# A hybrid decoder block on eight cores: the first MLP product of two tiles moved into the last tile's attention, and TensorE's long tasks there split into halves

### What is the reference?

```python
def reference(x, positions, ...):
    h = rms_norm(x, ln_pre_mix)
    z = h @ w_in + b_in
    c_q, c_kv, k_r, fq, fk, fv, f_logit, ga_logit, gb_logit = split(z)
    # mixer A: 8 heads of latent attention (keys of 64 + 32 rotary), mixer B: 8 heads of forgetting attention (64)
    y_mla = merge_heads(causal_attention(q_mla, k_mla, v_mla)) @ w_o_mla
    y_fox = merge_heads(causal_attention(q_fox, k_fox, v_fox, log_f_cum)) @ w_o_fox
    merged = sigmoid(ga_logit) * y_mla + sigmoid(gb_logit) * y_fox
    x = x + rms_norm(merged @ w_out, ln_post_mix)
    h2 = rms_norm(x, ln_pre_mlp)
    u = h2 @ w_ff1                                  # 1024 -> 4096
    m = square(relu(u)) @ w_ff2                     # 4096 -> 1024
    return x + rms_norm(m, ln_post_mlp)
```

### What does the change do?

The first product of tiles 0 and 1 (FF1, 64 tasks) moves from the tail into the attention of tile 3, mixed with the posts of tiles 1 and 2. There VectorE evicts it with the relu, GpSimd squares it, and the result goes through a small tile ("ast") to DRAM (A); it is loaded back into aT, whose layout changes, while the tail works on the tile before. The tail's order becomes tiles 2, 0, 1, 3. Gates of tiles 3, 2 and 1 are all computed first and go through DRAM. Six kinds of TensorE tasks of eight matmuls are issued beside attention as two tasks of four. The y stream is spread over all of tile 3's attention and no longer over seven eighths of it. h2st has one buffer instead of two, and stat half its columns.

```diff
+LAST = (2, 0, 1, 3)
+
+HALVED = ("kproj", "vproj", "qfox", "gate", "W", "FF1")
...
+        if task[0] in HALVED and stream == "y" and not early[0]:
+            P.pe(cost / 2, "half", *task, stream=stream)
+            cost /= 2
...
-        if j == 3:
-            P.on("sp", 1000, "sg_st", oc)
-        if oc == 7 and j != 2:
-            P.on("sp", 0, "ho_ld", (j + 1) % 4)
+        if j:
+            P.on("sp", 1000, "sg_st", j, oc)
+            if oc == 7:
+                P.on("sp", 0, "ho_ld", j - 1)
...
     def post_steps(j):
-        if j < 3:
+        if j:
+            out = [(0.0, lambda oc=oc: P.on("sp", 0, "sg_ld", j, oc)) for oc in range(2)]
+            out += [(1.9, lambda oc=oc: Yp(j, oc)) for oc in range(8)]
+        else:
             out = [x for oc in range(8) for x in ((3.5, lambda oc=oc: gate(j, oc)), (1.9, lambda oc=oc: Yp(j, oc)))]
...
+    def FF1_out(j, oc):
+
+        y(1750, "FF1", j, oc)
+        P.on("dve", 250, "FF1_ev", j, oc)
+        P.on("pool", 1000, "sq", j, oc)
+        if oc % 2:
+            P.on("sp", 1200, "a_st", j, oc // 2)
+
+    def mixed(a, b):
+
+        total = [sum(c for c, _ in x) for x in (a, b)]
+        spent, at, out = [0.0, 0.0], [0, 0], []
+        while at[0] < len(a) or at[1] < len(b):
+            i = 0 if at[1] == len(b) or at[0] < len(a) and spent[0] * total[1] <= spent[1] * total[0] else 1
+            step = (a, b)[i][at[i]]
+            out.append(step)
+            spent[i] += step[0]
+            at[i] += 1
+        return out
+
...
+    ps = [(0.0, lambda: P.on("sp", 0, "ho_ld", 3))]
+    loads = [pool_now("wout_ld", i) for i in range(8)] + [pool_now("ff1_ld", i) for i in range(4)]
+    for j in (3, 2, 1):
+        for oc in range(8):
+            ps.append((3.5, lambda j=j, oc=oc: gate(j, oc)))
+            if oc % 2:
+                ps.append((0.0, loads.pop(0)))
     ps += ot_steps(0)
-    for j in range(3):
-        ps_j = post_steps(j)
-        ps_j = ps_j[:16] + (ot_steps(j + 1) if j < 2 else []) + ps_j[16:]
-        if j < 2:
-            for i in range(2):
-                ps_j.insert(6 + 6 * i, (0.0, pool_now("ff1_ld", 2 * j + i)))
-        else:
-            for i in range(4):
-                ps_j.insert(16 + i, (0.0, pool_now("ff1_ld", 4 + i)))
-        ps += ps_j
+    first = post_steps(0)
+    ps += first[:16] + [(0.0, pool_now("ff1_ld", 4 + i)) for i in range(4)] + ot_steps(1) + first[16:]
     ps.append((0.0, lambda: P.on("sp", 0, "h2_ld", 0)))
+    for j in (1, 2):
+        steps = post_steps(j)
+        steps = steps[:10] + (ot_steps(2) if j == 1 else []) + steps[10:]
+        head = 6 if j == 1 else 0
+        ps += steps[:head]
+        ps += mixed([(1.75, lambda j=j, oc=oc: FF1_out(j - 1, oc)) for oc in range(32)], steps[head:])
+        ps.append((0.0, lambda j=j: P.on("sp", 0, "h2_ld", j)))
     ot3 = ot_steps(3)
     xs3 = x_steps(3)
-    n_p = len(xs3) // 8
-    merge(xs3[:n_p * 7], ps, end=0.97)
-    for _, step in xs3[n_p * 7:]:
-        step()
+    merge(xs3, ps, end=1.0)
...
-    sf_ = [(1.75, lambda oc=oc: with_banks([2, 3, 4, 5], cnt_f, lambda: FF1(0, oc, "pool" if oc % 4 == 3 else "dve"))) for oc in range(32)]
+    sf_ = [(1.75, lambda oc=oc: with_banks([2, 3, 4, 5], cnt_f, lambda: FF1(2, oc, "pool" if oc % 4 == 3 else "dve"))) for oc in range(32)]
...
-    for j in range(4):
-        if j:
+    P.on("sp", 0, "h2_ld", 3)
+    for j in LAST:
+        if j == 3:
             for oc in range(32):
                 FF1(j, oc, "pool" if oc % 2 else "dve")
...
+            if j in (2, 0):
+                P.on("sp", 0, "a_ld", LAST[LAST.index(j) + 1], t)
...
             def mm8(out, lhsT, rhs, task):
-                for fc in range(8):
+                for fc in part:
                     i = e.matmul(out, lhsT=lhsT(fc), rhs=rhs(fc), start=(fc == 0), stop=(fc == 7))
-                i.then_inc(*signal(*task))
-
+                if 7 in part:
+                    i.then_inc(*signal(*task))
+
+            halves = {task for task in order["pe"] if task[0] == "half"}
             for task in order["pe"]:
                 pe.begin(task)
+                part = range(4, 8) if ("half",) + task in halves else range(8)
+                if task[0] == "half":
+                    task, part = task[1:], range(4)
...
+                    if j < 2:
+                        pe.wait_ge(*done("a_ld", j, t))
                     for kc in range(32):
-                        pe.wait_ge(*done("sq", j, kc))
+                        if j >= 2:
+                            pe.wait_ge(*done("sq", j, kc))
                         pe.wait_ge(*done("w2_ld", kc // 8 * 8 + 7))
-                        i = e.matmul(yf(*task), lhsT=aT[:, kc, t * 128:(t + 1) * 128], rhs=w2(kc)[:, hf * 512:(hf + 1) * 512], start=(kc == 0), stop=(kc == 31))
+                        i = e.matmul(yf(*task), lhsT=aT[:, t, kc, :], rhs=w2(kc)[:, hf * 512:(hf + 1) * 512], start=(kc == 0), stop=(kc == 31))
...
+                elif name == "FF1_ev":
+                    j, oc = ix
+                    dve.wait_ge(*done("FF1", j, oc))
+                    if 32 * j + oc >= 2:
+                        dve.wait_ge(*done("sq", *divmod(32 * j + oc - 2, 32)))
+                    e.tensor_scalar(out=rl[:, oc % 2, :], in0=yf("FF1", j, oc), scalar1=0.0, scalar2=None, op0=ALU.max).then_inc(*signal(*task))
...
-            if j:
-                eng.wait_ge(*done("FF2", j - 1, 3, 1))
-            else:
+            r4, u = rl[:, oc % 2, :].rearrange("p (t c) -> p t c", t=4), 16 * j + oc // 2
+            if j == 3:
+                eng.wait_ge(*done("FF2", 1, 3, 1))
+            elif j == 2:
                 for sem, value in final(*X_TASKS):
                     eng.wait_ge(sem, value)
-            e.tensor_tensor(out=aT[:, oc, :], in0=rl[:, oc % 2, :], in1=rl[:, oc % 2, :], op=ALU.mult).then_inc(*signal(*task))
+            elif u >= 2:
+                eng.wait_ge(*done("a_st", *divmod(u - 2, 16)))
+            dst = aT[:, :, oc, :] if j >= 2 else ast[:, u % 2, :, oc % 2, :]
+            e.tensor_tensor(out=dst, in0=r4, in1=r4, op=ALU.mult).then_inc(*signal(*task))
...
-                        pool.wait_ge(*done("gate", 2, 7, 1))
+                        pool.wait_ge(*done("gate", 0, 7, 1))
...
                     sp.wait_ge(*done("H2_st", j, 3))
-                    sp.wait_ge(*done("gate", 2, 7, 1))
+                    sp.wait_ge(*done("gate", 0, 7, 1))
...
+                elif name == "a_st":
+                    j, u = ix
+                    for oc in (2 * u, 2 * u + 1):
+                        sp.wait_ge(*done("sq", j, oc))
+                    e.dma_start(out=A[j].rearrange("p (t k c) -> p t k c", t=4, k=32)[:, :, 2 * u:2 * u + 2, :], in_=ast[:, u % 2]).then_inc(*signal(*task))
+                elif name == "a_ld":
+                    j, t = ix
+                    for u in (14, 15):
+                        sp.wait_ge(*done("a_st", j, u))
+                    sp.wait_ge(*done("FF2", LAST[LAST.index(j) - 1], t, 1))
+                    if 4 * j + t:
+                        sp.wait_ge(*done("a_ld", *prev4(j, t, 1)))
+                    e.dma_start(out=aT[:, t].rearrange("p k c -> p (k c)"), in_=A[j][:, t * 4096:(t + 1) * 4096]).then_inc(*signal(*task))
```

More of the change, by code:

```diff
@@ L36 @@
     "kr_st": lambda p: 0, "kfx_st": lambda p: p % 2, "qfx_st": lambda q: 0, "qf_st": lambda k, m: m % 2, "qm_st": lambda k, t: 0,
-    "sg_st": lambda oc: oc % 2, "kt_ld": lambda n: n % NKV, "vv_ld": lambda n: n % NVV, "q_ld": lambda n: n % NQ,
+    "sg_st": lambda j, oc: oc % 2, "kt_ld": lambda n: n % NKV, "vv_ld": lambda n: n % NVV, "q_ld": lambda n: n % NQ,
     "o_st": lambda v: v % 2, "ot_ld": lambda j, m: m,
-    "sg_ld": lambda oc: oc % 2, "xo_ld": lambda j, t: 0, "x1_st": lambda j, t: t % 2, "h2_ld": lambda j: 0, "H2_st": lambda j, t: t % 2,
+    "sg_ld": lambda j, oc: oc % 2, "xo_ld": lambda j, t: 0, "x1_st": lambda j, t: t % 2, "h2_ld": lambda j: 0, "H2_st": lambda j, t: 0,
     "w2_ld": lambda kc: kc // 8, "x1_ld": lambda j, t: t % 2, "out_st": lambda j, t: t % 2, "rope_ld": lambda k: k % 2,
     "wfk_ld": lambda m: m, "wfq_ld": lambda m: 0, "wg_ld": lambda g: g // 4, "wo_ld": lambda i: i // 4, "wout_ld": lambda kc: 0,
-    "ff1_ld": lambda kc: 0, "ff2_cast": lambda i: 0, "tab_st": lambda k: 0, "ho_st": lambda k: 0, "ho_ld": lambda j: 0,
+    "ff1_ld": lambda kc: 0, "ff2_cast": lambda i: 0, "tab_st": lambda k: 0, "ho_st": lambda k: 0, "ho_ld": lambda j: 0, "a_st": lambda j, u: u % 2, "a_ld": lambda j, t: 0,
 }
@@ L48 @@
     "setup_pool": ("identf", "onesm", "vones", "pads", "ones_rows", "ropetab"), "setup_dve": ("consts", "posf", "rope0", "colb_ev", "gbcA_ev"), "sines": ("sin0", "sin_tab"),
-    "emptied": ("tr_ev", "kproj_ev", "krotT_ev", "ukproj_ev", "uvproj_ev", "qfox_ev", "qfull_ev", "qT_ev", "h2T_ev"),
+    "emptied": ("tr_ev", "kproj_ev", "krotT_ev", "ukproj_ev", "uvproj_ev", "qfox_ev", "qfull_ev", "qT_ev", "h2T_ev", "FF1_ev"),
```

(110 more changed lines are left out.)

### What did one profiled run look like?

One profiled execution on the slowest core, in us unless ns is written; L12 is line 12 of the kernel. 1 busy time (PEld: TensorE's weight loads), 2 busy tenths in 40 slices (PEclk: granted clock), 3 DMA queues, 4 the chain that ended last, 5 costly groups with the idle time before them and its releaser, 6 DMA issues.

```text
span 2157.0 us, 50593 instructions; the slowest of 8 cores (2139.4 to 2157.0 us)
## 1 busy us (share of the span) xinstructions
PE 1942.9 (90%) x18327; PEld 1138.3 (53%) x18534; DVE 752.2 (35%) x1582; ACT 1327.9 (62%) x1896; POOL 361.2 (17%) x416
## 2 busy tenths in 40 slices
PE   4777987899999989899988998997988989999998
PEld 2444664466666656555655555554555434444443
DVE  5656655655555645001131215123100721011111
ACT  3444763477777767798899888885898221212131
POOL 8212210111011110001100111010000312222221
PEclk9999998999999999999999999997799989999999
DMA  6776874577757685834443445256321552020201
GB/s 146 209 214 171 204 198 137 141 197 187 185 142 175 164 184 140 220 115 125 125 140 111 126 123 163 84 124 169 95 85 43 153 199 79 20 79 20 78 1 59
DMA packets 150633, 287.42 MB, mean 133 GB/s; under 512 B 45084, under 2 KB 93111, under 8 KB 147192
## 3 DMA queue, kind: packets, MB, share of 16 engines
q1 hardware_dynamic: 140386, 253.70, 40.9%
q0 software_dynamic: 8800, 29.84, 8.7%
q10 hardware_dynamic: 1206, 0.63, 0.2%
HBM read 239.83 MB, written 82.51 MB: 149 GB/s over the span
## 4 chain that ended last, share of the span: by engine, by line
PE 66%; ACT 16%; issue 6%; DMA 5%; DVE 5%; SPq 1%; ACTq 0%; POOL 0%; DVEq 0%; another core or an unknown queue 0%; POOLq 0%
PE yb L1065 19%; ACT PT L1474 14%; PE sp L1198 14%; PE oa L1221 7%; PE sp L1065 6%; PE sp L1267 5%; PE oa L1065 3%; PE oa L1267 3%; PE yb L1267 2%; PE yb L1244 2%; DMA KTf<-kfst_k 1%; DMA KT<-KR 1%; DMA X<-x1t 1%; PE yb L1087 1%; DMA KTm<-kust 1%
## 5 line engine op out<-in xcount | busy, mean ns | idle before, releaser
L1474 ACT ACTIVATE PT<-sp 128x1024 bf16<-128x1024 f32 x960 | 934.8, 1022 | 181.9 <-PE sp L1198 164.8
L1198 PE MATMUL sp<-QQ,KT 96*128 96x512 bf16 (+12 forms) x3328 | 645.5, 303 | 79.5 <-ACT PT L1474 45.3
L1221 PEld LDWEIGHTS oa<-VV,PT 128*128 128x128 bf16 x7680 | 362.1, 98 | 194.0 <-issue 21.1
L1221 PE MATMUL oa<-VV,PT 128*128 128x65 bf16 x7680 | 398.1, 195 | 7.7 <-DVE rd L1677 7.0
L1198 PEld LDWEIGHTS sp<-QQ,KT 96*128 96x128 bf16 (+1 forms) x3328 | 226.6, 98 | 190.8 <-issue 128.7
L1065 PE MATMUL yb<-h2T,wG 128*128 128x512 bf16 x573 | 141.1, 382 | 4.8 <-DMA h2T<-HOS 3.1
L1880 POOL TENSOR_TENSOR mgT<-mtmp 128x512 bf16<-128x512 f32 x32 | 40.5, 1266 | 497.0 <-DVE mtmp L1698 497.0
L1845 POOL COPY hTo<-hT 128x256 bf16<-128x256 bf16 x64 | 58.8, 939 | 356.8 <-DVE hT L1340 325.6
L1486 ACT ACTIVATE rl<-sp 128x512 bf16<-128x512 f32 x80 | 47.6, 597 | 106.4 <-PE sp L1065 100.8
L1065 PE MATMUL yb<-wfv,hT 128*128 128x512 bf16 x406 | 103.1, 397 | 10.6 <-DVE qmst L1340 3.7
L1677 DVE RECIPROCAL rd<-oa 128x4 f32<-128x4 f32 x64 | 11.5, 179 | 287.2 <-PE oa L1221 287.1
(11 more groups left out here) (346 smaller groups left out, 2476.1 us busy)
## 6 DMA issues: line engine op xcount, KB each, us to landing
xt<-xb SPq DMA_DIRECT2D x64, 512.0 KB, 6.4
VV<-Vm SPq DMA_DIRECT2D x40, 520.0 KB, 5.2
VV<-Vf SPq DMA_DIRECT2D x40, 520.0 KB, 4.4
KT<-KTm SPq DMA_DIRECT2D x80, 256.0 KB
KT<-KTf SPq DMA_DIRECT2D x80, 256.0 KB
KT<-KR SPq DMA_DIRECT2D x80, 128.0 KB
Vf<-vst SPq DMA_DIRECT2D x16, 520.0 KB, 5.1
Vm<-vmst SPq DMA_DIRECT2D x16, 520.0 KB, 6.7
```

Source lines behind the costliest of these rows:

```text
L1198: i = e.matmul(SP[sp][:, off:off + N], lhsT=KT[0:dk, n % NKV, (kb % 16) * 128:(kb % 16 + 1) * 128], rhs=QQ[0:dk, u % NQ, c0:c0 + N], start ...
L1221: i = e.matmul(OA[a][:, s * 65:(s + 1) * 65], lhsT=p128, rhs=VV[:, n // 2 % NVV, vo:vo + 65], start=new, stop=(last and blocks == 1))
L1474: i = e.activation(out=dst, in_=src, func=AF.Exp, scale=float(96 ** -0.5) if pr < 4 else 0.125)
```

### How long did it take before?

| what | value |
|---|---|
| median of three runs | 2162.47 us (2159.68 to 2162.7) |
| profiled execution, its own time | 2158.55 us |
| its span on the slowest core | 2157.0 us (eight cores: 2139.4 to 2157.0) |
| TensorE (PE) busy | 1942.9 us, 90% |
| ScalarE (ACT) busy | 1327.9 us, 62% |
| VectorE (DVE) busy | 752.2 us, 35% |
| GpSimd (POOL) busy | 361.2 us, 17% |
| DMA queue q1, share of 16 engines | 40.9% |
| first gate eviction / last exponential start at | 888.0 us / 1662.4 us |

### What did the forecast say?

TensorE, packed in the tail, sets the end; in the last tile's attention neither TensorE nor ScalarE is full. Tail -110 us, attention +24 us, sum -86 us, a few us back for evictions and DMA: 2080 us, range 2052 to 2120.

### Did it help?

Faster: a run takes 1.6% less time than it did.

| what | before | after |
|---|---|---|
| time, ratio of the comparison | 2162.59 us | 0.9836 (95% interval 0.98 to 0.9871), about 2127 us |
| profiled execution, its own time | 2158.55 us | 2127.22 us |
| its span on the slowest core | 2157.0 us (core 6) | 2125.8 us (core 2) |
| span of core 2 | 2154.2 us | 2125.8 us |

What follows compares the result with a forecast made beforehand.

Steps and rivals of the forecast that it cites:

- The tail: Behind the last tile's attention, TensorE packed: loses 512 matmuls of 0.215 us, 110 us, all on the path to the end.
- The attention stretch: Last tile's attention, 888 to 1664 us: takes the 110 us on TensorE, filled 92 to 93 per cent, grows 24 us.
- the forecast's own count of 740 us of TensorE's work: Attention of the last tile: 630 us of TensorE's work in 776 us before, 740 us with the moved product.
- The mis-sized term: Added to the sum: a few us back for the extra DMA, named together with evictions that hold the two shared banks.
- A smaller reading: Attention of the last tile: ScalarE needs 0.92 us for each of 593 blocks, in all 650 us of 776.
- The halves: Beside attention: halves of 0.86 us fit better than eight-matmul tasks of 1.7 us, which outlast the exponentials in stock; no separate gain.
- The stated way to the other side: Attention stays 81 per cent filled, stalls coming per task: 110 us cost 135 us, about 2188 us; slower had chance 0.08.

### Why was the prediction wrong?

**The main cause of the measured outcome.** Bursts of weight loads took most of what the moved product brought: 46 us of time in the change. With the same loads spaced by waits on TensorE's tasks, the changed kernel took 2082 us instead of 2127. Of that, 30 us came from the twelve loads that the change sends at once, with TensorE's order untouched, and 15 us from the last four, where a small part of its order changed behind the hole. The 35 us that were left are mostly those of the halves. With the halves alone the kernel before took 2131 us, so the move added 4 us, within the noise; in the other order, the change without halves took 2149 us, so the move alone gained 13 us and the halves 22. The move took 104 us off the tail, and the stretch of attention from the first gate on was 109 us longer with it than with the halves alone (808 against 699 us, with 546 blocks of exponentials left in both). With the loads spaced it was 767 us.

**The tail.** Said: it loses 110 us, all on the path to the end. Right: what lies behind the last exponential went from 493.9 to 390.0 us. TensorE shows no wait there for a load of the stored squares, and its only waits for DMA are 8.7 us for the second product's weights (6.1 before).

**The attention stretch, the step that failed.** Said: filled to 92 or 93 per cent it grows by 24 us, and a few us more go to evictions and the extra DMA. Attention ended 75.5 us later, in the mean of eight cores 69. By the forecast's own count of 740 us of TensorE's work, an estimate, that is a filling of 740 / (776 + 69) = 88 per cent. With the loads spaced attention ended 29 us later in that mean (15 on core 2), a filling of 92 per cent, as forecast. The mis-sized term is the one for DMA, put at a few us: the bursts cost 46 us. Not all of that is new, since spacing the loads of the kernel before gained 13 us there (2162.6 to 2149). The change's own share is thus some 33 us of the 47 by which the forecast missed. That the spaced kernel meets the forecast of 2080 us is in part luck, because it is also rid of those 13 us, which the forecast did not count.

A smaller reading was also off. The forecast took 0.92 us as ScalarE's time for a block; over the 593 blocks it is 574.6 / 593 = 0.97 us. ScalarE then needs some 680 of the 776 us and not 650, still not full.

**How a load off the path came onto it.** The plan lets each weight load begin behind a TensorE task; the program has no such wait. Before, GpSimd's own work stood between four loads of 1 MB, which went out at 1002, 1033, 1226 and 1258 us. The change puts the gates of three tiles first, in which GpSimd has nothing to do, and stores them by DMA: twelve loads, 6.29 MB, went out in 6.4 us at 915 us, where before it was eight, of 2.1 MB. The pieces of keys and values were loaded at the same time: values landed in 21.5 us (median on core 2, 4.1 with the loads spaced; 5.2 to 13.4 and 3.9 to 6.1 us on the other cores), and TensorE stood 10.5 us for one piece of keys on core 2. The second burst, four loads of 1 MB within 7 us, was there before too, at 1433 us, with TensorE busy for 16.9 of 25 us beside it; the change moved it to 1285 us, where TensorE waited 14.0 us for a load of attention outputs. In the attention stretch of the kernel before, from 888 to 1664 us, the DMA engines were busy 45% of the time, which seems to leave room; the forecast did not ask what still holds each load back once the order changes. In the Trainium skill, "DMA: Bandwidth & Descriptors", section "Queues, rings and completion order", each DMA engine takes turns between the queues that have work for it; the trace fits that, with 43.0% of the engines' time for GpSimd's queue and 34.4% for the other from 915 to 1000 us, but does not show the turns.

**The clock made each hole dearer.** From 925 to 1000 us the granted clock was 0.87, 0.75 and 0.50 in three windows of 25 us; 0.50 is the lower level, 1.2 of 2.4 GHz. With the loads spaced it was 1.00 in all three. In the change it was 0.50 from about 962.5 to 1000 us (core 2). That fall came some 4 us before the 10.5 us wait for keys, behind 11 us in which TensorE worked with stops of 0.16 to 0.97 us, and the clock stayed low for 23 us after the wait, while TensorE was busy. Of the 75 us some 22 us of clock were lost (0.13 + 0.25 + 0.50 of 25 us), an estimate from above: 5 of them fall into the wait, in which no matmul ran. The clock was also 0.50 from 922 to 928 us, within and behind a wait of 4.0 us for the input of the gates. The Trainium skill, "TensorE: Matmul & The Clock Gate", Part 1, has the idle array fall to half its clock; the trace agrees there, and what set off the fall at 962.5 us is not shown.

**The halves.** Said: halves of 0.86 us fit better beside the exponentials; no sum of their own was given. Right in kind: alone they brought 2162.6 to 2131 us, and ScalarE's wait for gates from 31.0 to 3.2 us. With the loads of the change spaced, the halves took that wait from 34.5 to 7.1 us and the time from 2111 to 2082 us. So the wait for gates falls by nearly as much as the time. A likely reason, not tested by itself: a gate's eviction stands in ScalarE's order before later exponentials, and with halves it waits for the second half only.

**The stated way to the other side.** Said: the filling stays at 81 per cent because stalls come with each task, and the time is 2188 us. That was not what happened: the lost time came in two holes and not with each task, and spacing loads closed them. What the forecast lacked was a rival with the DMA queue in it.

**What stays open.** The halves and the spaced loads were not run together on the kernel before, so what the move alone is worth on top of both is known only by sums: some 35 to 40 us. Which part of the 31 us of the halves comes from the stage with the projections was not separated. Nor was the part of the 15 us that could come from the changed order of TensorE behind the second hole.

### What carries over to other kernels?

Where a plan spaces prefetches only by the order of the issuing engine, moving that engine's work sends them all at once: give each load a wait on the task that it should follow, or read the issue times of every prefetch anew after reordering. When work is moved from a packed tail into a stretch with room, look for what in that stretch lands just in time, and price the move by the latest of those loads; an average DMA share does not show it. Splitting long tasks beside a pipeline of two engines can pay even when nothing else moves: here 31 us of 2163, with tasks of eight matmuls split into two of four. Other lengths were not tried.

### What did the runs show of the hardware?

While 6.29 MB were loaded in one burst on GpSimd's queue, loads of 520 KB on SyncE's queue landed in 5.2 to 21.5 us (medians of the eight cores from 915 to 1000 us), and in 3.9 to 6.1 us when those loads were spaced. With the spaced loads TensorE was busy for 69.4 of 75 us from 925 to 1000 us at the full clock, against 57.6 us with the burst. With the burst the granted clock was 0.50 for the last 37 us of that stretch, and in the last 23 of these TensorE was busy nearly all the time. In the tail, TensorE was busy for 53.7 or 54.0 of 54 us on all eight cores at once (1890 to 1944 us) at a granted clock of 1.00.
